# A hybrid attention layer on one core: the closing stage joins attention's block, and GpSimd makes some of its operands during the memory heads

## The chip, the core and the metric

The kernel runs on one core of a Trainium2 chip. The core has engines that run side by side, each with its own list of instructions: TensorE (PE in the rows, with its weight loads as PEld), VectorE (DVE), ScalarE (ACT), GpSimd (POOL) and SyncE (SP), which here only starts DMA transfers. Engines wait for each other by semaphores. The metric is the device time of one execution in microseconds (us), the median of several runs.

## What is computed

One decoder layer over 4096 tokens of width 1024, in float32, cut to what matters here:

```python
u = rms_norm(h, pre_norm); proj = u @ w_in              # one input projection
oa = banded_attention(window 128, sinks)                 # heads A
ob = weighted sum of three dilated attentions            # heads B
sc = einsum('bshd,bmhd->bhsm', qc * scale, mk)           # heads C: 4 heads, 256 memory tokens
oc = einsum('bhsm,bmhd->bshd', softmax(sc), mv)
y = concatenate([oa * silu(ga), ob * silu(gb), oc * silu(gc)]) 
y = einsum('bse,ed->bsd', y, w_out)                      # output projection, 1024 x 1024
h = h + rms_norm(y, post_norm)
```

The change concerns the end of heads C and the last two lines.

## The kernel before, in words

There are three stages, each a block of its own: `project_stage`, `attend_stage` and `finish_stage`. Where one block ends, every engine waits until all engines have come to the end of theirs, and only then goes on: this is the meeting.

**Attention.** Heads run in the order B, A, C. A head is taken in two phases (two halves of the tokens). The four memory heads (C) make eight phases of eight slots each. In a slot TensorE makes scores (lines 1360 and 1361), VectorE adds a mask and takes the negated maximum (1462), ScalarE makes the exponentials (1628); a phase later VectorE scales them (1551, in place in SBUF), TensorE transposes them (1431), ScalarE copies the transposes out of PSUM (1652), TensorE multiplies with the values (1415), and VectorE multiplies by the gate (1606), which raises the phase's `done_sem`. After the last phase's scores there is one more round, without new scores, of 15 slots. In it `begin_closing_scalar` and `begin_closing_vector` put the first work of the closing stage between the slots. All orders are written out by hand: an engine's instructions run in the order in which the program lists them.

**Closing.** The output projection takes 16 pairs of token tiles (256 tokens each). For each pair seven products (j = 0 to 6) of quarter matrices are made, a scheme of Strassen's kind with seven products in place of eight. Each operand is split into a high part (rounded to the matmul's float32r) and a low part (what is left), and each product is 12 matmuls of 512 columns: high by high, high by low, low by high for four blocks k (lines 1980 to 1982 and 2305 to 2307). `START` gives the order for the first pair: 2, 0, 3, 1, 4, 5, 6. For every j the weights' parts must be made once. `w_sums[1]` is the weight difference of product 2, `b11` (a quarter of the weights) that of product 0.

- Products 2 and 0 of the first pair are made at the end of attention's block (`BEGUN` = 2). Their weight parts come from VectorE (`w2_hi`, `w2_lo`, lines 1841 to 1848; `w0_lo`, 1857 and 1860) and ScalarE (`w0_hi`, 1817 and 1819) in the last round.
- Then the meeting (line 1884), and then `finish_stage`. For j = 3, 1, 4, 5, 6 ScalarE makes the weights' high part (2148) and the high part of y (2158), VectorE the low parts (2080 and 2214), and TensorE waits for both. From j = 4 on a product also waits for a `join` (2222, 2230, 2234), in which VectorE adds up what earlier products left in PSUM.
- After that come the pairs. A pair's first four products need y's parts of this pair, its products 4 to 6 also the pair's three joins. In the loop VectorE joins pair i just before it makes the parts of pair i + 1. Each token tile ends with the norm: `norm` on VectorE (2239 to 2255) with a square root on ScalarE (2165).

GpSimd does little in attention: it starts seven transfers of weights, each as soon as a phase has been done.

```python
                if n == 0 and late(i):
                    pe.wait_ge(normed, 2 * i - 2)
                if j >= 4:
                    pe.wait_ge(joined, 3 * i + j - 3)
```

Of the kernel before, what the change touches and what calls it, by code (L numbers as in the profile page):

```python
# [27 lines left out]
P = 128  # L28
# [1671 lines left out]
def attend_stage(nc, io, sc, early, probs, ahead):  # L1700

    with ExitStack() as ctx:
# [103 lines left out]
        def begin_closing_scalar(act, i):  # L1806
# [18 lines left out]
        def begin_closing_vector(dve, i):  # L1825
# [4 lines left out]
            w2, parts = ahead.w_sums[1], slice(0, half // 2)  # L1830
            if i in (5, 7, 10):
                parts = slice(half // 2, half)
# [5 lines left out]
            if i == 4:  # L1838
                dve.wait_ge(ahead.w_sums_moved, 128)
                dve.wait_ge(C.scores_ready, C.TOTAL)  # L1840
                nc.vector.tensor_copy(ahead.w2_hi[:, parts, :], w2[:, parts, :])
            if i == 5:
                nc.vector.tensor_copy(ahead.w2_hi[:, parts, :], w2[:, parts, :]).then_inc(ahead.w2_hi_ready, 1)
            if i == 6:
                dve.wait_ge(ahead.w2_hi_ready, 1)
                nc.vector.tensor_tensor(ahead.w2_lo[:, parts, :], w2[:, parts, :], ahead.w2_hi[:, parts, :].bitcast(F32), ALU.subtract)
            if i == 7:
                nc.vector.tensor_tensor(ahead.w2_lo[:, parts, :], w2[:, parts, :], ahead.w2_hi[:, parts, :].bitcast(F32),
                                        ALU.subtract).then_inc(ahead.w_lo_ready, 1)
# [5 lines left out]
            if i == 9:  # L1855
                dve.wait_ge(ahead.w_hi_ready, 1)
                nc.vector.tensor_tensor(ahead.w0_lo[:, parts, :], ahead.b11[:, parts, :], ahead.w0_hi[:, parts, :].bitcast(F32),
                                        ALU.subtract)
            if i == 10:
# [24 lines left out]
        with nc.Block() as block:  # L1884
            @block.sync
            def _(sp):
# [79 lines left out]
                for s in range(2):  # L1966
                    C.store(3, s)
# [55 lines left out]


def finish_stage(nc, io, sc, out, ahead):

# [438 lines left out]
```

## Time and profile before

| | us |
|---|---|
| three runs, median (lowest to highest) | 2151.91 (2147.87 to 2163.85) |
| the profiled execution, its own time | 2153.32 |
| its span, first to last instruction | 2151.2 |
| TensorE busy | 2048.5 (95%) |
| VectorE busy | 1559.8 (73%) |
| ScalarE busy | 1347.5 (63%) |
| GpSimd busy | 115.2 (5%) |

The profiled execution took 2.1 us outside its span, and it lies 1.4 us above the median of the runs. A profile row of instructions gives the start in us from the span's start, the duration, the engine, the line in the kernel, the operation, what it writes and reads, the shape, a count where equal ones follow each other, and in brackets how long the engine had been idle and what ended that. Durations of neighbours overlap a little, so the pitch from start to start is what an instruction costs in a row. The closing stage's tiles carry the name of the place they lie in: `f_ps` are the products in PSUM, `parts_hi` and `parts_lo` are y's parts, `far_and_middle_values` holds `w2_hi`, and `w_hi` in a row of before is `w0_hi`.

### The profile page before, as it was taken

The page shows a single profiled execution, that of the slowest core. Times are in us where ns is not written, and L with a number is a line of the kernel's source. Part 1 is how long each engine was busy: PE and PEld are TensorE (multiplying, and loading weights), DVE is VectorE, ACT ScalarE, POOL GpSimd, SP SyncE. Part 2 cuts the span into 40 slices and gives each one's busy share as a digit, 9 for nine tenths or more (in the row PEclk, how much of TensorE's full clock was granted, in tenths as well). Part 3 has the DMA queues.
Part 4 walks back from the last instruction along what each step waited for, and adds up shares of the span by engine and source line. Part 5 has one row for each costly group of instructions (what it writes and reads, how often), then busy time and mean ns, then how long its engine had stood idle before and what let it go on. Part 6 is the DMA issues. An engine that isn't in the chain of part 4 may idle for free. (4 is left out here: it accounts for less than half of the span.)

```text
span 2151.2 us, 39357 instructions
## 1 busy us (share of the span) xinstructions
PE 2048.5 (95%) x12892; PEld 1723.5 (80%) x12892; DVE 1559.8 (73%) x4414; ACT 1347.5 (63%) x3522; POOL 115.2 (5%) x116
## 2 busy tenths in 40 slices
PE   5999899999999999999899999999999999899998
PEld 4787778888888888888788888888788888688886
DVE  6564674546654574446589899899799998888886
ACT  7454454554554464343699899899699997533333
POOL 1232310000000000001100000000000000000000
PEclk7999999999999999999889999899899999999999
DMA  4576576776476667588876596696869896345543
GB/s 158 154 232 212 181 232 174 228 247 208 157 228 207 225 205 220 187 291 276 210 148 135 121 178 129 123 183 123 166 155 219 228 258 184 105 163 169 175 160 113
DMA packets 351736, 401.40 MB, mean 187 GB/s; under 512 B 105616, under 2 KB 255248, under 8 KB 346688
## 3 DMA queue, kind: packets, MB, share of 16 engines
q1 hardware_dynamic: 343120, 364.80, 61.5%
q0 software_dynamic: 8432, 34.30, 5.0%
q8 instruction: 97, 1.59, 0.3%
q14 instruction: 87, 0.71, 0.1%
HBM read 255.62 MB, written 143.39 MB: 185 GB/s over the span
## 5 line engine op out<-in xcount | busy, mean ns | idle before, releaser
L854 PE MATMUL p_ps<-p_u_hi,p_w_hi 128*128 128x512 f32 x1344 | 535.5, 398 | 27.8 <-DVE p_p_c L739 10.5
L856 PE MATMUL p_ps<-p_u_hi,p_w_lo 128*128 128x512 f32 x1344 | 527.0, 392 | 0.0
L855 PE MATMUL p_ps<-p_u_lo,p_w_hi 128*128 128x512 f32 x1344 | 526.6, 392 | 0.0
L570 DVE TENSOR_TENSOR p_w_lo<-p_w_raw,p_w_hi 128x512 fp32r<-128x512 f32 x336 | 248.0, 738 | 329.2 <-ACT p_w_hi L423 327.7
L1628 ACT ACTIVATE probs<-probs,a_stat 128x256 f32<-128x256 f32 (+1 forms) x896 | 435.6, 494 | 39.4 <-DVE a_stat L1462 37.0
L423 ACT ACTIVATE p_w_hi<-p_w_raw 128x512 fp32r<-128x512 f32 x336 | 210.7, 627 | 332.0 <-PE p_ps L856 304.6
L854 PEld LDWEIGHTS p_ps<-p_u_hi,p_w_hi 128*128 128x128 f32 x1344 | 254.4, 189 | 87.8 <-DVE p_u_lo L577 12.6
L856 PEld LDWEIGHTS p_ps<-p_u_hi,p_w_lo 128*128 128x128 f32 x1344 | 254.1, 189 | 54.4
L855 PEld LDWEIGHTS p_ps<-p_u_lo,p_w_hi 128*128 128x128 f32 x1344 | 254.7, 189 | 50.3
L1462 DVE CUSTOM_DVE_ANT_0 probs<-a_ps_s,fixed 128x256 f32<-128x256 f32 (+1 forms) x704 | 251.5, 397 | 50.9 <-PE a_ps_s L1361 48.2
L1431 PE MATMUL a_ps_t<-fixed,probs 128*128 128x128 f32 x1660 | 262.7, 280 | 25.7 <-ACT a_pT L1652 18.0
L1551 DVE TENSOR_SCALAR probs<-probs,a_coef 128x256 f32<-128x256 f32 (+1 forms) x896 | 264.2, 340 | 3.0
L1652 ACT ACTIVATE a_pT<-a_ps_t 128x512 f32<-128x512 f32 (+1 forms) x412 | 232.6, 566 | 19.2 <-PE a_ps_t L1431 19.1
L1415 PE MATMUL a_ps_o<-a_pT,a_v 128*64 128x128 f32 x3320 | 239.8, 284 | 0.0
L1360 PE MATMUL a_ps_s<-k_hi,q 128*128 128x256 f32 (+1 forms) x672 | 218.0, 343 | 11.2 <-PEq L266 4.8
L1431 PEld LDWEIGHTS a_ps_t<-fixed,probs 128*128 128x128 f32 x1660 | 194.9, 144 | 42.0 <-DVE probs L1551 27.8
L1415 PEld LDWEIGHTS a_ps_o<-a_pT,a_v 128*64 128x64 f32 x3320 | 184.5, 139 | 37.1 <-issue 35.1
L1361 PE MATMUL a_ps_s<-k_lo,q 128*128 128x256 f32 (+1 forms) x672 | 192.3, 303 | 0.0
L1628 ACT ACTIVATION_READ_ACCUMULATOR probs<-probs,a_stat 128x1 f32 x896 | 180.1, 201 | 0.0
L1360 PEld LDWEIGHTS a_ps_s<-k_hi,q 128*128 128x128 f32 x672 | 138.0, 205 | 41.2 <-issue 31.3
L1361 PEld LDWEIGHTS a_ps_s<-k_lo,q 128*128 128x128 f32 x672 | 139.0, 207 | 0.0
L2305 PE MATMUL f_ps<-f_w_hi,parts_hi 128*128 128x512 f32 x304 | 120.1, 395 | 8.8 <-DVE parts_lo L2214 5.2
(234 smaller groups left out, 2799.5 us busy)
## 6 DMA issues: line engine op xcount, KB each, us to landing
p_w_raw<-in_w_in SPq DMA_DIRECT2D x156, 256.0 KB, 3.7
p_w_raw<-scratch_w_s SPq DMA_DIRECT2D x144, 256.0 KB, 3.6
scratch_qk_hi<-p_out_a SPq DMA_DIRECT2D x80, 256.0 KB, 4.0
scratch_qk_lo<-p_out_b SPq DMA_DIRECT2D x80, 256.0 KB, 4.1
a_v<-scratch_v SPq DMA_DIRECT2D x40, 512.0 KB, 7.9
scratch_gate<-p_out_a SPq DMA_DIRECT2D x64, 256.0 KB, 3.9
scratch_v<-p_out_a SPq DMA_DIRECT2D x256, 64.0 KB, 2.2
a_gate<-scratch_gate SPq DMA_DIRECT2D x64, 256.0 KB, 5.9
```

What stands on the lines that cost most here:

```text
L570: nc.vector.tensor_tensor(w_lo[:, m % 3, :, :], w_raw[:, entry(j, g), :, :], w_hi[:, m % 3, :, :].bitcast(F32), ALU.subtract).then_inc(w_l ...
L854: nc.tensor.matmul(bank, hi, u_hi[j][:, k, :], start=j < 2 and k == 0, stop=False, skip_group_check=True)
L855: nc.tensor.matmul(bank, hi, u_lo[j][:, k, :], start=False, stop=False, skip_group_check=True)
L856: last = nc.tensor.matmul(bank, lo, u_hi[j][:, k, :], start=False, stop=k == KH - 1, skip_group_check=True)
L1360: nc.tensor.matmul(out, w, keys_of(keys_hi, u), start=True, stop=False)
L1361: last = nc.tensor.matmul(out, w, keys_of(keys_lo, u), start=False, stop=True)
L1415: last = nc.tensor.matmul(place_of(ps_o[j * HD:(j + 1) * HD, bank % 2, :], u), v[name][:, half, tile, :], pT[:, e % 4, j, at * P:(at + 1) ...
L1431: last = nc.tensor.transpose(ps_t[:, e % 2, j, at * P:(at + 1) * P], probs[:, s, 2 * e + j, at * P:(at + 1) * P], ident[:])
L1462: last = nc.vector.tensor_tensor_reduce(out=probs[:, s, 2 * slot + j, a:], in0=ps_s[:, slot % NS, j, a:], in1=masks[u.kind][:, a:], scale= ...
L1551: last = nc.vector.tensor_scalar(place, place, coef[:, s, u.column:u.column + 1], None, ALU.mult)
L1628: last = nc.scalar.activation(place, place, ACT.Exp, scale=-1.0, bias=stat[:, s, 0, u.column:u.column + 1], accum_out=stat[:, s, 1, u.colu ...
L1652: nc.scalar.activation(pT[:, e % 4, :, a[0]:], ps_t[:, e % 2, :, a[0]:], ACT.Copy).then_inc(turned_copied, 1)
```

## The change

It does four things.

1. `finish_stage` becomes `closing`, whose programs each engine runs straight after attention's rounds in the same block. The meeting is gone; what it guarded is now guarded by semaphores (`C.turned`, `C.values_done`).
2. `w2_hi`, `w2_lo` and `w0_hi` are made by GpSimd, in 12 instructions of 128x512 each, among the phases of the memory heads. VectorE keeps `w0_lo`, a little earlier in the last round.
3. ScalarE takes a square root of a constant before the weights of product 1, which loads its table there.
4. The joins of the second pair (i = 1) move ahead of the norm of the first pair's second tile.

Two functions cut to their core; line breaks and names otherwise as in the code:

```diff
-def finish_stage(nc, io, sc, out, ahead):
+def closing(nc, io, sc, out, ahead, ctx, C):
...
     def w_low(dve, j):
-        dve.wait_ge(w_hi_ready, START.index(j))
+        dve.wait_ge(w_hi_ready, START.index(j) - 1)
...
     # ScalarE
     def pair(i, b, more):
-        if not isinstance(i, int) or i > 0:
+        if not isinstance(i, int) or i > 1:
             copy(i, b)
...
         square(o[:, b, 1, 0:CHUNK], 2)
+        if isinstance(i, int) and i == 0:
+            copy(1, 1)
         root(i, 1)
     for j in START[BEGUN:]:
-        if j in (1, 3, 6):
+        if j == 3:
+            act.wait_ge(C.turned, C.TOTAL)
             act.wait_ge(ahead.w_sums_moved, 128)
+        if j == 1:
+            nc.scalar.activation(ss[:, 0, 4:5], ahead.ident[:, 0:1], ACT.Sqrt).then_inc(first_rooted, 1)
+            act.wait_ge(first_rooted, 1)
+            act.wait_ge(C.values_done, C.TOTAL)
...
     # VectorE
     def pair(i, b, more):
-        if not isinstance(i, int) or i > 0:
+        if not isinstance(i, int) or i > 1:
             for step in range(3):
                 join(i, b, step)
...
             for j in range(4, NM):
                 low(i + 1, 1 - b, j)
+        if isinstance(i, int) and i == 0:
+            for step in range(3):
+                join(1, 1, step)
         norm(i, b, 1)
...
 def begin_closing_scalar(act, i):
-            if i == 5:
-                act.wait_ge(ahead.w_loaded, 16 * KD + 48)
-                act.wait_ge(groups[1].values_done, groups[1].TOTAL)
-            if 5 <= i < 8:
-                nc.scalar.activation(ahead.w0_hi[:, i - 5, :], ahead.b11[:, i - 5, :], ACT.Copy)
-            if i == 8:
-                nc.scalar.activation(ahead.w0_hi[:, 3, :], ahead.b11[:, 3, :], ACT.Copy).then_inc(ahead.w_hi_ready, 1)
...
 # GpSimd
-                for n in range(3):
-                    pool.wait_ge(C.done_sem, (1 + n) * NC)
-                    load_w(n)
+                def w2_high(k):
+                    nc.gpsimd.tensor_copy(ahead.w2_hi[:, k, :], ahead.w_sums[1][:, k, :]).then_inc(ahead.w2_ready, 1)
+                def w2_low(k, done):
+                    pool.wait_ge(ahead.w2_ready, done)
+                    nc.gpsimd.tensor_tensor(ahead.w2_lo[:, k, :], ahead.w_sums[1][:, k, :], ahead.w2_hi[:, k, :].bitcast(F32),
+                                            ALU.subtract).then_inc(ahead.w2_ready, 1)
+                def w0_high(k):
+                    nc.gpsimd.tensor_copy(ahead.w0_hi[:, k, :], ahead.b11[:, k, :]).then_inc(ahead.w0_hi_ready, 1)
+                pool.wait_ge(C.done_sem, NC)
+                load_w(0)
...
+                w2_high(0)
+                w2_high(1)
+                pool.wait_ge(C.done_sem, 2 * NC)
+                load_w(1)
+                w2_high(2)
+                w2_low(0, 1)
+                pool.wait_ge(C.done_sem, 3 * NC)
+                load_w(2)
+                w2_low(1, 2)
+                pool.wait_ge(C.done_sem, 4 * NC)
+                w2_low(2, 3)
+                pool.wait_ge(ahead.w_loaded, 16 * KD + 48)
+                w0_high(0)
+                pool.wait_ge(C.done_sem, 5 * NC)
+                w0_high(1)
+                w0_high(2)
+                pool.wait_ge(C.done_sem, 6 * NC)
+                w0_high(3)
+                pool.wait_ge(C.scores_ready, C.TOTAL)
+                w2_high(3)
+                w2_low(3, 7)
```

Where instructions move, first on GpSimd, from the last of the old loads to the end of attention's block (`far_and_middle_values` is `w2_hi`, `w_sum` holds `w_sums[1]` and then `w2_lo`, `w_hi` is `w0_hi`):

```order
-L2010 DMA probs<-in_w_out 128x4x512 x3
-L1884 UNCONDITIONAL_BRANCH
+L2272 UNCONDITIONAL_BRANCH
+L2280 DMA w_sum<-scratch_w_sums 128x2048 x4
+L2286 DMA probs<-in_w_out 128x4x512
+L2293 CAST far_and_middle_values<-w_sum 128x512 x2
+L2286 DMA probs<-in_w_out 128x4x512
+L2293 CAST far_and_middle_values<-w_sum 128x512
+L2297 TENSOR_TENSOR w_sum<-w_sum,far_and_middle_values 128x512
+L2286 DMA probs<-in_w_out 128x4x512
+L2297 TENSOR_TENSOR w_sum<-w_sum,far_and_middle_values 128x512 x2
+L2301 CAST w_hi<-probs 128x512 x4
```

Casts and subtractions now stand between and behind the three loads; a last cast and a last subtraction of `w2` follow behind these rows.

Next on ScalarE, at the seam between attention's last round and the closing stage; first before the change, then with it (`f_w_hi`, then `w_hi`, are the weights' high parts):

```order
L1823 ACTIVATE parts_hi<-probs 128x512
L1652 ACTIVATE a_pT<-a_ps_t 128x512 x2
L1884 UNCONDITIONAL_BRANCH
L2142 UNCONDITIONAL_BRANCH
L2148 ACTIVATE f_w_hi<-w_sum 128x2048
L2158 ACTIVATE parts_hi<-probs 128x512
L2148 ACTIVATE f_w_hi<-w_sum 128x2048
```

```order
L2104 ACTIVATE parts_hi<-probs 128x512
L1652 ACTIVATE a_pT<-a_ps_t 128x512 x2
L1809 ACTIVATE w_hi<-w_sum 128x2048
L1819 ACTIVATE parts_hi<-probs 128x512
L1861 ACT_TABLE_LOAD
L1861 ACTIVATE ss<-fixed 128x1
L1809 ACTIVATE w_hi<-w_sum 128x2048
```

The meeting's branches are gone, so the last copy of a transpose is followed at once by the high parts for product 3, and a table load stands ahead of those for product 1.

Last on VectorE, in the first pair, from the sum of its second tile's first half on; first before the change, then with it:

```order
L2270 TENSOR_TENSOR probs<-probs,f_ps 128x512
L2214 TENSOR_TENSOR parts_lo<-probs,parts_hi 128x512 x3
L2239 TENSOR_TENSOR f_ss<-f_ss 128x1
L2241 TENSOR_SCALAR f_ss<-f_ss 128x1
L2243 RECIPROCAL f_ss<-f_ss 128x1
L2246 SCALAR_TENSOR_TENSOR probs<-probs,f_ss 128x1024
L2255 TENSOR_TENSOR probs<-probs 128x1024
L2222 TENSOR_TENSOR probs<-probs,f_ps 128x512
```

```order
L1937 TENSOR_TENSOR probs<-probs,f_ps 128x512
L1881 TENSOR_TENSOR parts_lo<-probs,parts_hi 128x512 x3
L1889 TENSOR_TENSOR probs<-probs,f_ps 128x512
L1897 TENSOR_TENSOR probs<-probs,f_ps 128x512
L1901 TENSOR_TENSOR probs<-probs,f_ps 128x512
L1906 TENSOR_TENSOR ss<-ss 128x1
L1908 TENSOR_SCALAR ss<-ss 128x1
```

The joins of pair 1 (2222 before, 1889 to 1901 now) stood behind the norm and now stand ahead of it.

## Rows read from the trace of the kernel before

**Rows 1.** Timeline, TensorE: start us, us, engine, line, op, out<-in, count [idle before <-releaser].
```profile
1820.70 0.66 PE L1431 MATMUL a_ps_t<-fixed,probs 128*128 128x128 f32 x4 [1.00 <-DVE probs L1551]
...
1823.18 0.50 PE L1980 MATMUL f_ps<-far_and_middle_values,parts_hi 128*128 128x512 f32 x1
...
1834.11 0.70 PE L2305 MATMUL f_ps<-f_w_hi,parts_hi 128*128 128x512 f32 x1 [5.19 <-DVE parts_lo L2214]
...
1850.10 0.39 PE L2305 MATMUL f_ps<-w_hi,parts_hi 128*128 128x512 f32 x1
...
1864.40 0.47 PE L2305 MATMUL f_ps<-f_w_hi,parts_hi 128*128 128x512 f32 x1 [3.26 <-DVE probs L2222]
...
1874.29 0.39 PE L2305 MATMUL f_ps<-w_hi,parts_hi 128*128 128x512 f32 x1
```

**Rows 2.** Stretches: length; PE, PEld, DVE, ACT, POOL busy; PEclk; DMA share; GB/s.
```profile
1834.10:1837.60 3.50, 3.49 (x9) 2.73 (x10) 3.50 (x3) 3.50 (x4) 0.00 (x0) 0.52 0.00 0
...
1864.40:1868.70 4.30, 4.30 (x12) 3.40 (x13) 4.20 (x7) 1.07 (x2) 0.00 (x0) 0.60 0.92 297
...
1885.50:2142.00 256.50, 255.51 (x1128) 211.33 (x1126) 211.60 (x358) 98.92 (x240) 0.00 (x0) 1.00 0.47 157
```

**Rows 3.** Timeline, ScalarE, at and behind the meeting.
```profile
1829.22 1.91 ACT L2148 ACTIVATE f_w_hi<-w_sum 128x2048 fp32r<-128x2048 f32 x1 [7.23 <-PEq L1884]
...
1853.57 1.28 ACT L2165 ACT_TABLE_LOAD   x1
```

**Rows 4.** Timeline, VectorE, the sixth phase's last gate product, and the last round.
```profile
1806.87 0.69 DVE L1606 TENSOR_TENSOR a_gate<-a_ps_o,a_gate 128x512 f32<-128x512 f32 x1
...
1814.38 0.68 DVE L1841 CAST far_and_middle_values<-w_sum 128x1024 fp32r<-128x1024 f32 x1
...
1817.24 1.21 DVE L1846 TENSOR_TENSOR w_sum<-w_sum,far_and_middle_values 128x1024 fp32r<-128x1024 f32 x1
```

**Rows 5.** Timeline, VectorE, closing stage.
```profile
1831.16 2.29 DVE L2080 TENSOR_TENSOR f_w_lo<-w_sum,f_w_hi 128x2048 fp32r<-128x2048 f32 x1 [4.64 <-ACT f_w_hi L2148]
...
1847.05 0.69 DVE L2214 TENSOR_TENSOR parts_lo<-probs,parts_hi 128x512 fp32r<-128x512 f32 x1
...
1860.29 0.16 DVE L2239 TENSOR_TENSOR f_ss<-f_ss 128x1 f32<-128x1 f32 x1
...
1863.57 0.68 DVE L2222 TENSOR_TENSOR probs<-probs,f_ps 128x512 f32<-128x512 f32 x1
...
1871.77 0.69 DVE L2267 TENSOR_TENSOR probs<-probs,f_ps 128x512 f32<-128x512 f32 x1 [1.01 <-PE f_ps L2307]
...
1882.75 0.69 DVE L2222 TENSOR_TENSOR probs<-probs,f_ps 128x512 f32<-128x512 f32 x1 [0.34 <-PE f_ps L2307]
```

**Rows 6.** Timeline, GpSimd, elementwise work of the projection stage.
```profile
9.01 1.26 POOL L943 TENSOR_TENSOR p_w_raw<-p_w_raw 128x512 f32<-128x512 f32 x1 [8.55 <-DMA p_w_raw<-in_w_in]
...
50.74 2.14 POOL L943 TENSOR_TENSOR p_w_raw<-p_w_raw 128x512 f32<-128x512 f32 x1 [36.59 <-DMA p_w_raw<-in_w_in]
...
1019.66 2.29 POOL L996 CAST q<-q 128x512 fp32r<-128x512 f32 x4 [3.07 <-DMA q<-scratch_qk_lo]
```

**Rows 7.** Timeline, VectorE, beside the second of them.
```profile
51.68 0.69 DVE L736 TENSOR_TENSOR p_ps<-p_ps,p_p_c 128x512 f32<-128x512 f32 x1
52.28 1.16 DVE L570 TENSOR_TENSOR p_w_lo<-p_w_raw,p_w_hi 128x512 fp32r<-128x512 f32 x1
```

**Rows 8.** One phase of the memory heads as a stretch, columns as in rows 2.
```profile
1769.40:1781.60 12.20, 12.20 (x134) 10.84 (x131) 11.42 (x52) 11.95 (x43) 0.75 (x1) 1.00 1.07 300
```

**Rows 9.** Timeline, VectorE: one wait in the memory heads.
```profile
1789.42 0.69 DVE L1606 TENSOR_TENSOR a_gate<-a_ps_o,a_gate 128x512 f32<-128x512 f32 x1 [2.38 <-DMA a_gate<-scratch_gate]
```

**Rows 10.** Timeline, TensorE: products with values around that wait.
```profile
1787.38 1.09 PE L1415 MATMUL a_ps_o<-a_pT,a_v 128*64 128x128 f32 x16
...
1790.42 1.09 PE L1415 MATMUL a_ps_o<-a_pT,a_v 128*64 128x128 f32 x16
...
1795.10 1.09 PE L1415 MATMUL a_ps_o<-a_pT,a_v 128*64 128x128 f32 x16
```

More of the change, by code:

```diff
@@ L1702, in attend_stage, with attend_and_finish @@
+def attend_and_finish(nc, io, sc, out, early, probs, ahead):
     with ExitStack() as ctx:
@@ L1837, in begin_closing_vector @@
                 nc.vector.tensor_tensor(s2, s1, a11, ALU.subtract).then_inc(ahead.summed, 1)
-            if i == 4:
-                dve.wait_ge(ahead.w_sums_moved, 128)
+            if i in (5, 6):
+                parts = slice(0, half // 2) if i == 5 else slice(half // 2, half)
+                dve.wait_ge(ahead.w0_hi_ready, half)
                 dve.wait_ge(C.scores_ready, C.TOTAL)
-                nc.vector.tensor_copy(ahead.w2_hi[:, parts, :], w2[:, parts, :])
-            if i == 5:
-                nc.vector.tensor_copy(ahead.w2_hi[:, parts, :], w2[:, parts, :]).then_inc(ahead.w2_hi_ready, 1)
+                low = nc.vector.tensor_tensor(ahead.w0_lo[:, parts, :], ahead.b11[:, parts, :], ahead.w0_hi[:, parts, :].bitcast(F32),
+                                              ALU.subtract)
             if i == 6:
[L1845 to L1849, printed above, removed]
+                low.then_inc(ahead.w_lo_ready, 1)
             if i == 8:
@@ L1867, in begin_closing_vector @@
             if i == 12:
-                dve.wait_ge(ahead.w_lo_ready, 2)
+                dve.wait_ge(ahead.w_lo_ready, 1)
                 nc.vector.tensor_tensor(s3, a11, a21, ALU.subtract).then_inc(ahead.summed, 1)
@@ L1882, in rounds @@
             round_(None, c, b, d)
+        after = closing(nc, io, sc, out, ahead, ctx, groups[2])
         with nc.Block() as block:
@@ L1967, in _ @@
                     C.store(3, s)
+                after.sync(sp)
             @block.tensor
@@ L1974, in _ @@
                 for n, (j, bank, w_hi, w_lo) in enumerate(((2, 1, ahead.w2_hi, ahead.w2_lo), (0, 0, ahead.w0_hi, ahead.w0_lo))):
-                    pe.wait_ge(ahead.w_lo_ready, n + 1)
+                    if j == 2:
+                        pe.wait_ge(ahead.w2_ready, 8)
+                    else:
+                        pe.wait_ge(ahead.w_lo_ready, 1)
                     pe.wait_ge(ahead.y_lo_ready, n + 1)
@@ L1984, in _ @@
                     last.then_inc(ahead.multiplied, 1)
+                after.tensor(pe)
             @block.vector
@@ L1989, in _ @@
                 rounds(dve, vector_round, lambda g: g.vector_parts(dve))
+                after.vector(dve)
             @block.scalar
@@ L1994, in _ @@
                 rounds(act, scalar_round, lambda g: g.scalar_parts(act))
+                after.scalar(act)
             @block.gpsimd
@@ L2015, in _ @@
                     load_sum(n)
-                for n in range(3):
-                    pool.wait_ge(C.done_sem, (1 + n) * NC)
-                    load_w(n)
+                def w2_high(k):
[8 more added lines that the diff above has]
+                load_w(0)
+                pool.wait_ge(ahead.w_sums_moved, 128)
+                pool.wait_ge(A.values_done, A.TOTAL)
+                w2_high(0)
[19 more added lines that the diff above has]
+                w2_low(3, 7)
                 for g in (B, A):
@@ L2351, in build @@
         probs = ctx.enter_context(nc.sbuf_tensor("probs", [P, 2, B_UNITS, 2 * P], F32))
+        with ExitStack() as places:
+            w_lo = places.enter_context(nc.sbuf_tensor("w_lo", [P, 7 * KD // 2, CHUNK], F32R))
+            w_hi = places.enter_context(nc.sbuf_tensor("w_hi", [P, 7 * KD // 2 - 1, CHUNK], F32R))
+            ss = places.enter_context(nc.sbuf_tensor("ss", [P, 2, 6], F32))
         room = probs[:, :, 0:2 * B_UNITS // 3, :].rearrange("p s u n -> p s (u n)")
@@ L2373, in build @@
             y_loaded=[sem(f"y_loaded{b}") for b in range(2)], x_loaded=[sem(f"x_loaded{b}") for b in range(2)])
-        attend_stage(nc, io, sc, early, probs, ahead)
-        finish_stage(nc, io, sc, out, ahead)
+        attend_and_finish(nc, io, sc, out, early, probs, ahead)
 def residue(n):
```

502 lines of the change are left out of this document (241 added, 261 removed).

## The prediction

> **What bounds the kernel now.** I read TensorE's timeline first, at the seam between the memory heads and the closing stage, and then what the other engines did there. TensorE is busy for 95% of the span, so a gain must come out of the places where it waits. In the closing stage's long run it makes 1128 matmuls in 255.51 us [rows 2], 0.2265 each: a product of 12 costs 2.72 us, a pair of seven products 19.03. Measured by that, two places lose time.
>
> The first pair starts at 1823.18 with the two products made inside attention's block, and the second pair starts at 1850.10 [rows 1]: 26.92 us for 19.03 of work, 7.89 lost. Most is the wait of 5.19 until 1834.11. ScalarE had been idle for 7.23 us until TensorE came to the meeting [rows 3], and only then could it make the parts for product 3, which VectorE must finish. Behind the wait the granted clock reads 0.52 for 3.5 us [rows 2], about the lower of the two levels (1.2 of 2.4 GHz).
>
> The second pair takes from 1850.10 to 1874.29 [rows 1], 24.19 us, 5.16 lost: a wait of 3.26 for the pair's first join (line 2222), and a clock of 0.60 for 4.3 us behind it [rows 2]. VectorE came late to that join: it had done the norm of the first pair's second tile just before, from 1860.29 to 1863.57, 3.28 us [rows 5].
>
> A third, smaller wait lies in the last round of the memory heads: 1.00 us for VectorE's scaling [rows 1].
>
> **The meeting goes.** ScalarE's 7.23 us of idling began at 1821.99, behind its last copy of a transpose: now it makes the parts for product 3 from there on. To say how much that brings, I follow VectorE, the engine with the most to do here.
>
> VectorE's last round loses two casts of 0.6 (pitch; 0.68 shown) and two subtractions of 1.1 (1.21 shown) that stood ahead of its last scalings [rows 4], 3.5 us, and gets the two subtractions of `w0_lo` ahead of them, 2.3. So the last scaling comes 1.2 us earlier, which covers TensorE's wait of 1.00 [rows 1]. Product 2 then starts at 1822.2. Its operands come from GpSimd, whose last three instructions follow the sixth phase, whose last gate product ends at 1807.5 [rows 4], and need some 2.4 us; 12 us are to spare.
>
> Behind the last values, which end where product 2 starts, VectorE makes the last gate product (line 1606, 0.69 [rows 4], some 0.6 of pitch) and is free at 1822.9. ScalarE is free 1.0 earlier than before, at 1821.0, and takes 1.8 for the first high parts (pitch of the 1.91 row [rows 3]): 1822.8. So VectorE's chain for products 3, 1, 4, 5, 6 starts at 1822.9 and not at 1831.16 [rows 5]. It ran without a gap until 1847.05, 15.9 us. It gets one wait: ScalarE now has the table load, 1.28 [rows 3], and a root ahead of the parts for product 1, which puts them at about 1826.6, where VectorE wants them at 1825.7: 0.9. The chain ends at 1822.9 + 15.9 + 0.9 = 1839.7, and TensorE's seventh product, which waits for it, ends 2.72 later, at 1842.5. Without waits TensorE would be there at 1822.2 + 19.03 = 1841.2. So 1.3 us of waits are left, in pieces under 1 us before products 5 and 6. The second pair starts at 1842.5 in place of 1850.10: **7.6 gained**.
>
> **The joins of the second pair.** Before, the first join started 32.41 us after the chain (1863.57 - 1831.16 [rows 5]). The norm of 3.28 no longer stands ahead, nor does the table load of 1.28; the 0.9 is added: 1822.9 + 32.41 - 3.28 - 1.28 + 0.9 = 1851.7, done at 1852.3. TensorE asks for it four products into the pair, at 1842.5 + 10.9 = 1853.4. The wait and its slow clock, 5.16, go. The price is that the norm now stands ahead of what VectorE does next. The third pair's first join started at 1882.75, 51.59 after the chain's start [rows 5]. Take off the table load and the two waits for TensorE in that stretch (1.01 and 0.34), add 0.9 and some 0.3 of waiting for product 3 in the moved joins: 1822.9 + 51.59 - 1.28 - 1.35 + 1.2 = 1873.1, done at 1873.7. TensorE asks at 1842.5 + 19.03 + 10.9 = 1872.4 and waits 1.3. From then on VectorE has time over (211.60 busy of 256.50 [rows 2]) and the loop runs as before. The third pair ends at 1881.9 in place of 1874.29 + 19.03 = 1893.3: **11.4 gained** in all.
>
> **GpSimd among the memory heads.** This term speaks against the change. A subtraction of 128x512 took GpSimd 1.26 us alone, a cast 0.57 (2.29 for four) [rows 6]; the eight casts and four subtractions make 9.6. In the memory heads TensorE has no gap: busy for 12.20 us of 12.20, VectorE for 11.42 [rows 8]. Do the two engines hold each other up? In the projection stage one subtraction took 2.14 in place of 1.26 [rows 6], and beside it VectorE's addition with an input in PSUM took 0.69, one with both inputs in SBUF 1.16 [rows 7], where pitches of 0.6 are usual. So there is a hold, for some forms. No row of before shows the form that counts here, the scaling in SBUF (line 1551, two in each slot), beside GpSimd's work.
>
> The Trainium skill ("SBUF — State Buffer", section "Who interferes with whom") says that GpSimd and VectorE share a pair of ports as an exclusive lock for a whole instruction, that instructions such as `tensor_scalar` can take it, and that one with at most one SBUF input outside the two-port modes does not; rows 7 agree. By that rule the scaling is held by what is left of a GpSimd instruction, and if each hits it fully, this is the case of 4.1 us below.
>
> What does a hold cost? One wait of VectorE in this stage is on record, 2.38 us for a gate [rows 9]. TensorE's groups of values were 3.04 us apart, and then 4.68 [rows 10]: it lost 1.64, so 0.74 was taken up. The twelve instructions come in six bursts, one behind each of the phases 1 to 6, of 1.14, 1.83, 1.26, 1.83, 1.14 and 2.40 us. If all of it holds VectorE and each burst has 0.74 taken up, 0.40 + 1.09 + 0.52 + 0.40 + 1.66 = 4.1 reach TensorE; the fourth burst runs ahead of that gate wait and hides in it. The lower bound is nothing, the upper 9.6. I take half of the 4.1, **2.0**, because VectorE's other work in a slot (lines 1462 and 1606) reads PSUM, like the instruction that rows 7 show unheld.
>
> **Sum.** 11.4 - 2.0 = 9.4. The profiled execution took 2153.3, which gives 2143.9; the median of the runs lies 1.4 lower: 2151.9 - 9.4 = 2142.5. The transfers stay where they were: the loads on GpSimd's queue still follow their phases, and none has more than one burst ahead of it; SyncE's stores lose only the meeting.
>
> **Rivals.**
> - *GpSimd hides entirely and the new waits are shorter*: 11.4 to 12.7 gained (12.7 without the third pair's 1.3), 2139.2 to 2140.5. For it: VectorE has 0.8 us free in a phase [rows 8]. Against: ScalarE has as little as TensorE.
> - *GpSimd holds VectorE more*: from 4.1 up to all 9.6 on the path, 1.8 to 7.3 gained, 2144.6 to 2150.1. For it: the rows with 1.16 and 2.14. Against: the 0.74.
> - *The clock falls again*: TensorE's left waits of 1.3 each drop it as those of 5.19 and 3.26 did. Behind 3.26 it cost 5.16 - 3.26 = 1.9; twice that leaves 5.6 gained, 2146.3. Against: the wait of 1.00 shows no slow matmul behind it (a group of four took 0.66 [rows 1]).
> - *Slower*: GpSimd's instructions cost much more on these tiles than on the projection's, and hold VectorE as long. The six bursts at k times the price put about 9.6k - 4.5 on the path; from k = 1.7 on this eats the 11.4, at k = 3 it gives 2151.9 - 11.4 + 24 = 2164. Against it: every clean row of the projection stage is near 1.26.
> - *The meeting's wait stays as another*: VectorE's chain, not the meeting, is the limit already. Then only the start at 1822.9 would count; it is in the sum.
>
> **Chances.** The forecast, 7.3 to 11.4 gained, 2140.5 to 2144.6: 0.52. GpSimd hidden: 0.18. Held more: 0.18. Clock: 0.07. Slower: 0.05. The range leaves out the last and takes in the scatter of the runs at the fast end (the lowest lies 4 below the median): 2137 to 2150. A per cent is 21.5 us, about what a measurement of this kernel can tell from no change, since its three runs span 16. Nothing that I can sum reaches 21.5 of gain, so faster by over 1% has 0.04, within 1% 0.93, slower 0.03.
>
> **What would show it.** In the changed profile TensorE's wait ahead of product 3 should be gone and the clock 1.0 from the first product on; the table load stands before the weights of product 1; no wait ahead of the second pair's fifth product; one of about 1 us in the third pair. The memory heads' phases should stay at 12.2 us, with scalings here and there longer by up to 1.2. If phases are longer by 2 us, GpSimd was priced too low; if the low clock shows in the first pairs, the waits that are left are the cause; if TensorE waits over 2 us before products 5 or 6, VectorE's chain started later than 1822.9.

## The result, and the profile after

The changed kernel takes 2137.22 us, the median of 13 runs (2131.08 to 2140.76); 13 runs of the kernel before, beside it, have the median 2149.25. The medians lie 12.0 us apart. The ratio on record, taken over the runs, is 0.9934, 95% interval 0.9919 to 0.9950: 14.2 us faster, 10.7 to 17.4. So it is faster by 0.6 to 0.7%, inside the forecast's "within 1%" and just inside its range, but 5.3 us below the 2142.5 forecast, and the 9.4 us forecast as the gain lie below that interval.

Read against [rows 1]: TensorE's waits in the closing stage, from the waits view (engine, tile, line, who was waited for: us in total, times, longest), and the rows of its timeline where product 2, the second pair, the third pair and the third pair's fifth product start.

```profile
PE f_ps L1974 <- DVE probs L1889: 1.3, 1, 1.3
PE f_ps L1974 <- DVE probs L1901: 0.5, 1, 0.5
PE f_ps L1974 <- DVE probs L1897: 0.4, 1, 0.4
```

```profile
1817.09 0.50 PE L2253 MATMUL f_ps<-far_and_middle_values,parts_hi 128*128 128x512 f32 x1
...
1837.87 0.39 PE L1974 MATMUL f_ps<-w_hi,parts_hi 128*128 128x512 f32 x1
...
1856.91 0.39 PE L1974 MATMUL f_ps<-w_hi,parts_hi 128*128 128x512 f32 x1
...
1869.25 0.50 PE L1974 MATMUL f_ps<-w_hi,parts_hi 128*128 128x512 f32 x1 [1.30 <-DVE probs L1889]
```

The wait of 5.19 and the wait of 3.26 are gone. The first pair takes 20.78 us from product 2 on (26.92 before), the second 19.04 (24.19), and the third has the new wait of 1.30. Three stretches of the same execution, one for each pair, answer to [rows 2] (columns as there):

```profile
1817.00:1837.80 20.80, 19.93 (x88) 15.61 (x85) 19.97 (x21) 14.19 (x17) 0.00 (x0) 1.00 0.20 56
1837.80:1856.80 19.00, 19.00 (x86) 15.73 (x85) 16.89 (x30) 8.31 (x21) 0.00 (x0) 1.00 0.38 124
1856.80:1877.50 20.70, 19.40 (x86) 15.73 (x85) 17.96 (x32) 8.71 (x22) 0.00 (x0) 1.00 0.65 213
```

The granted clock is 1.00 in all three, where [rows 2] had 0.52 and 0.60. On ScalarE and VectorE the chain for product 3 starts where TensorE starts product 2 (timelines, to be read against [rows 3, 5]):

```profile
1815.79 1.90 ACT L1809 ACTIVATE w_hi<-w_sum 128x2048 fp32r<-128x2048 f32 x1
...
1818.23 1.28 ACT L1861 ACT_TABLE_LOAD   x1
```

```profile
1818.07 2.28 DVE L1744 TENSOR_TENSOR w_lo<-w_sum,w_hi 128x2048 fp32r<-128x2048 f32 x1
...
1821.72 2.29 DVE L1744 TENSOR_TENSOR w_lo<-w_sum,w_hi 128x2048 fp32r<-128x2048 f32 x1 [0.76 <-ACT w_hi L1809]
```

In the memory heads GpSimd works and VectorE's scaling (line 1551, a pair of which takes 0.61 otherwise) waits. Timelines of both engines, behind the first, second and third phase:

```profile
1741.04 1.25 POOL L2293 CAST far_and_middle_values<-w_sum 128x512 fp32r<-128x512 f32 x2
...
1753.21 0.62 POOL L2293 CAST far_and_middle_values<-w_sum 128x512 fp32r<-128x512 f32 x1
1753.79 1.29 POOL L2297 TENSOR_TENSOR w_sum<-w_sum,far_and_middle_values 128x512 fp32r<-128x512 f32 x1
...
1766.05 1.30 POOL L2297 TENSOR_TENSOR w_sum<-w_sum,far_and_middle_values 128x512 fp32r<-128x512 f32 x1
```

```profile
1741.10 1.34 DVE L1551 TENSOR_SCALAR probs<-probs,a_coef 128x256 f32<-128x256 f32 x2
...
1753.29 2.21 DVE L1551 TENSOR_SCALAR probs<-probs,a_coef 128x256 f32<-128x256 f32 x2
...
1766.08 1.69 DVE L1551 TENSOR_SCALAR probs<-probs,a_coef 128x256 f32<-128x256 f32 x2
```

Eight pairs are held, by 6.6 us together. Six of them end some 0.1 to 0.4 behind the end of GpSimd's burst; the two behind the fifth and the sixth phase (0.97 and 0.96) get through behind the burst's first cast. The forms that read PSUM (lines 1462 and 1606) are not held: none of theirs is more than 0.01 longer than before, and r6 below shows both inside GpSimd's instructions.

**Two stretches for all kernels.** The runs of one kernel span 10 to 30 us, so single steps are read from the traces. I cut each trace at two marks. The first is GpSimd's first load of `b11`, which follows the end of the memory heads' first phase; the second is TensorE's first product of 2. Stretch A lies between the marks (the rest of the memory heads and the last round), stretch B runs from the second mark to the end of the span. Of the kernel before, of the same kernel run again, and of the kernel after, as stretches (columns as in [rows 2]; A, then B):

```profile
1745.29:1823.18 77.89, 75.40 (x810) 65.55 (x807) 71.48 (x291) 70.98 (x227) 2.29 (x3) 1.00 0.81 220
1823.18:2151.20 328.02, 308.99 (x1346) 254.35 (x1344) 267.36 (x437) 128.85 (x293) 0.00 (x0) 0.98 0.44 146
```

```profile
1726.85:1803.44 76.59, 75.22 (x810) 65.53 (x806) 71.47 (x291) 71.03 (x227) 2.29 (x3) 1.00 0.80 223
1803.44:2129.90 326.46, 307.97 (x1346) 253.88 (x1344) 267.07 (x437) 128.87 (x293) 0.00 (x0) 0.98 0.45 146
```

```profile
1740.27:1817.09 76.82, 75.88 (x811) 65.53 (x807) 75.92 (x290) 70.89 (x224) 12.49 (x15) 1.00 0.81 225
1817.09:2135.40 318.31, 305.99 (x1346) 251.86 (x1344) 264.65 (x434) 127.88 (x294) 0.00 (x0) 0.99 0.46 150
```

The first mark lies at 1745.29 and at 1726.85 in two executions of the same kernel: what comes ahead of it, which the change does not touch, scatters by 18 us, and A + B only from 405.9 to 403.05. The stretches ahead of the mark in these two executions:

```profile
0.00:1745.29 1745.29, 1664.15 (x10742) 1403.61 (x10744) 1220.93 (x3688) 1147.62 (x3003) 112.93 (x113) 0.97 0.71 193
0.00:1726.85 1726.85, 1650.94 (x10742) 1392.81 (x10744) 1219.55 (x3688) 1146.93 (x3003) 114.38 (x113) 0.98 0.72 195
```

TensorE is busy for 13.2 us more with the same 10742 matmuls, at a mean granted clock of 0.97 in place of 0.98; VectorE and ScalarE are busy for about as long in both. So 13 of the 18 us lie in slower matmuls. All kernels, with their times and the ratio to the kernel before on the same chip, where before has the median 2149.25 (after), 2151.78 (r1 to r4), 2148.95 (r5 to r8) and 2150.31 (r9 to r12):

| kernel | A | B | A + B | median us | ratio, 95% interval |
|---|---|---|---|---|---|
| before | 77.89 | 328.02 | 405.9 | 2149.25 | 1 |
| before, again (r5) | 76.59 | 326.46 | 403.1 | 2150.19 | 1.0003, 0.9973 to 1.0033 |
| after | 76.82 | 318.31 | 395.1 | 2137.22 | 0.9934, 0.9919 to 0.9950 |
| after, again (r1) | 77.54 | 318.27 | 395.8 | 2139.91 | 0.9947, 0.9922 to 0.9972 |
| after, third (r9) | 76.59 | 318.29 | 394.9 | 2138.44 | 0.9966, 0.9945 to 0.9987 |
| meeting back (r2) | 77.37 | 325.76 | 403.1 | 2149.26 | 1.0016, 0.9992 to 1.0040 |
| joins back (r3) | 77.71 | 319.30 | 397.0 | 2142.19 | 0.9952, 0.9930 to 0.9974 |
| meeting and joins back (r10) | 77.09 | 326.73 | 403.8 | 2150.02 | 1.0000, 0.9981 to 1.0019 |
| parts back (r4) | 76.52 | 319.92 | 396.4 | 2141.89 | 0.9958, 0.9936 to 0.9979 |
| early table load out (r7) | 77.67 | 317.96 | 395.6 | 2137.44 | 0.9934, 0.9910 to 0.9958 |
| GpSimd's work four times (r6) | 86.51 | 318.34 | 404.9 | 2144.40 | 0.9975, 0.9952 to 0.9998 |
| subtractions in quarters (r11) | 77.52 | 318.32 | 395.8 | 2140.66 | 0.9951, 0.9931 to 0.9970 |
| joins of all pairs ahead (r8) | 77.15 | 315.81 | 393.0 | 2138.15 | 0.9954, 0.9936 to 0.9972 |
| the same, again (r12) | 77.51 | 315.86 | 393.4 | 2135.13 | 0.9951, 0.9929 to 0.9972 |

B repeats to 0.07 us where nothing in it was changed (318.27 to 318.34 in five traces of the kernels with the change); in the two of before it differs by 1.6, and A differs by 1.1 among the nine traces with GpSimd's work once and whole. One of r2's 12 runs, at 2170.66 us with a granted clock of 0.962 where the others have 0.969 and more, is left out of its median and ratio.

### The profile page after: what moved, and what is told of

It is laid out like the page before. It is cut to its first block, busy times and chain, and to the rows that moved or that the text cites. A ratio compares the mean times of both kernels' runs of the same rounds, so it can differ in the third digit from the quotient of the medians.

```text
span 2135.4 us, 39355 instructions
## 1 busy us (share of the span) xinstructions
PE 2040.4 (96%) x12892; PEld 1716.3 (80%) x12892; DVE 1559.2 (73%) x4410; ACT 1346.5 (63%) x3519; POOL 125.1 (6%) x128
## 4 chain that ended last, share of the span: by engine, by line
PE 33%; DVE 8%; ACT 5%; issue 2%; DMA 2%; SPq 0%; DVEq 0%; ACTq 0%
PE a_ps_o L1415 7%; PE a_ps_t L1431 6%; PE f_ps L1974 4%; PE f_ps L1976 4%; PE f_ps L1975 4%; PE a_ps_s L1360 4%; ACT probs L1628 3%; PE a_ps_s L1361 3%; DVE probs L1462 3%; DVE probs L1551 2%; DVE probs L1582 1%; DMA q<-scratch_qk_lo 1%; ACT a_pT L1652 1%; DMA scratch_y<-a_gate 1%; DMA a_gate<-scratch_gate 1%
## 5 line engine op out<-in xcount | busy, mean ns | idle before, releaser
L1551 DVE TENSOR_SCALAR probs<-probs,a_coef 128x256 f32<-128x256 f32 (+1 forms) x896 | 270.1, 345 | 3.0
L1974 PE MATMUL f_ps<-w_hi,parts_hi 128*128 128x512 f32 x364 | 142.0, 390 | 2.2 <-DVE probs L1889 1.3
L1976 PE MATMUL f_ps<-w_hi,parts_lo 128*128 128x512 f32 x364 | 141.7, 389 | 0.0
```

The source lines that it names most:

```text
L1551: last = nc.vector.tensor_scalar(place, place, coef[:, s, u.column:u.column + 1], None, ALU.mult)
```

## The experiments

All start from the changed kernel and undo or alter one part, unless said otherwise.

### The kernels again: r1, r5, r9

> The changed kernel once more, with a profile, to see what repeats. Theory A (the change acts only from the memory heads on; what its first profile showed in front of them, 5 us, is scatter between executions): from the end of phase 1 of the memory heads to the end of the span 395 us again (395.1 before in the changed kernel's profile, 405.9 in that of the kernel before), while the end of phase 1 itself lies anywhere from 1737 to 1747; ratio to the kernel before 0.994 to 0.996. Rival B (the change also shortens something ahead of the memory heads): phase 1 ends near 1740 again, and the ratio stays at 0.993 or under.

> The kernel before once more, with a profile. Theory A (scatter ahead of the memory heads): from the end of their phase 1 to the end of the span 406 us again, the end of phase 1 itself anywhere from 1737 to 1747. Rival B (the change shortens something ahead of them): phase 1 ends near 1745 again.

> The changed kernel on another chip. Theory S (the stretches account for the change, and what lies ahead of the memory heads only scatters): from the end of the memory heads' first phase to the end of the span 395.1 to 395.8, as in the two traces at hand, 9.0 below the mean of the two traces of before (405.9 and 403.05); the time 9 below before's median, give or take 4, since the medians scatter. Theory L (the change also moves something ahead of the memory heads): the same stretch, but a time 12 to 14 below, and the mark of the first phase's end again earlier than before's.

By the ratios, after is 11.4 and 7.3 us faster than before on two more chips (11.9 by the medians on each), with B at 318.27 and 318.29. The expectations for r1 held, and r9 came out 0.2 below the stretch expected for it. Those for r5 missed: 403.1 where 406 was expected, and the first mark at 1726.85, outside 1737 to 1747. Before, run again, shows in its waits the two of [rows 1] nearly unchanged, but not the same clock behind them. Waits, and the stretches behind the first and behind the second wait:

```profile
PE f_ps L2305 <- DVE parts_lo L2214: 5.2, 1, 5.2
PE f_ps L2305 <- DVE probs L2222: 3.1, 1, 3.1
PE a_ps_t L1431 <- DVE probs L1551: 1.0, 1, 1.0
```

```profile
1814.40:1819.60 5.20, 5.19 (x12) 4.14 (x13) 5.20 (x4) 5.20 (x6) 0.00 (x0) 0.50 0.00 0
1844.60:1848.90 4.30, 4.21 (x19) 3.50 (x20) 4.20 (x7) 0.98 (x2) 0.00 (x0) 1.00 0.89 272
```

Behind 5.19 the clock stays at the lower level for 5.2 us instead of 3.5; behind 3.09 it does not fall at all, where [rows 2] show 0.60 behind 3.26. The second pair takes 22.40 here and 24.19 in the trace that the prediction read. So 1.8 of the 5.16 that it booked for that pair belong to one execution. The first pair takes 27.12 here and 26.92 there.

### The meeting back: r2

```diff
-                after.vector(dve)        # so for all four engines
+        with nc.Block() as block:
+            block.vector(after.vector)
```

> The closing programs stand in a block of their own again, so that the meeting is back; GpSimd's parts, the early table load and the moved joins stay. Theory A (the meeting is the largest term): TensorE waits some 5 us ahead of product 3 and shows the low clock behind it, from phase 1 to the end 401 to 402.5 us, 6 to 7.3 us more than with the change. Rival C (VectorE's chain is the limit, whatever lets it start): under 3 us more.

B grows by 7.45, and TensorE waits for product 3 as before:

```profile
PE f_ps L1974 <- DVE parts_lo L1881: 5.2, 1, 5.2
PE f_ps L1974 <- DVE probs L1889: 1.3, 1, 1.3
```

This is the largest part of the gain, and a little more than the 6 to 7.3 us expected. The time is 9.4 above that of after on the same chip (2149.26 against 2139.91), and level with before.

### The second pair's joins back: r3, and with the meeting: r10

```diff
-            if not isinstance(i, int) or i > 1:
+            if not isinstance(i, int) or i > 0:
                 for step in range(3):
                     join(i, b, step)
...
-        if isinstance(i, int) and i == 0:
-            for step in range(3):
-                join(1, 1, step)
```

(ScalarE's copies for them likewise; r10 has this edit and that of r2. So r10 keeps the early table load beside GpSimd's work, which its expectation leaves out.)

> The joins of the second pair stand behind the norm of the first pair's second tile again, all else as in the change. Theory A: that join ends 3.3 us later, at a point where TensorE had 1.0 to spare, so a wait of about 2.4 us in the second pair, 1.7 of slow clock behind it if the clock falls, and the third pair's wait of 1.3 gone: 1 to 3 us more than with the change, 396 to 398 from phase 1 to the end. Rival: the whole loss of the second pair in the kernel before, 5.2 us.

> The meeting and the order of the joins as before; only GpSimd's work among the memory heads is kept. Theory S: first phase to product 2 some 77.4 (as in the other kernels with that work), product 2 to the end 326.5 to 328.0 as before; so 404 to 405.5, and the time equals before's within 4 us. If the order of the joins matters only behind the meeting, VectorE's wait ahead of the second pair's fifth product is 3 again. Theory L: the time is over 5 us off before's although the two stretches are not.

B grows by 1.0, from 318.3 to 319.30, as the expectation has it (1 to 3), not by the 3.9 (5.16 less 1.3) that the prediction booked for the norm and the table load together. The wait of the second pair returns, shorter and without a slow clock; TensorE's row and the stretch behind it, of r3:

```profile
1860.35 0.47 PE L1969 MATMUL f_ps<-w_hi,parts_hi 128*128 128x512 f32 x1 [2.35 <-DVE probs L1887]
```

```profile
1860.30:1864.60 4.30, 4.25 (x19) 3.55 (x20) 4.20 (x7) 1.02 (x2) 0.00 (x0) 1.00 0.85 268
```

It is shorter than before's 3.26 and 3.09, but not because the meeting is gone: with the meeting back too, r10, it is 2.33. Rows of r10, VectorE behind the table load, and TensorE where the second pair starts and where it waits:

```profile
1835.49 2.29 DVE L1744 TENSOR_TENSOR w_lo<-w_sum,w_hi 128x2048 fp32r<-128x2048 f32 x1 [1.08 <-ACT w_hi L1809]
```

```profile
1851.65 0.39 PE L1969 MATMUL f_ps<-w_hi,parts_hi 128*128 128x512 f32 x1
...
1865.02 0.47 PE L1969 MATMUL f_ps<-w_hi,parts_hi 128*128 128x512 f32 x1 [2.33 <-DVE probs L1887]
```

The early table load makes VectorE wait 1.08 in its chain, and the first pair takes 28.18 (from product 2 at 1823.47) where before's two traces have 26.92 and 27.12. TensorE so comes to the second pair 1.1 to 1.3 later, and the join, which no longer has the table load in the norm ahead of it, only 0.3 later (the wait ends 41.55 behind product 2, in before 41.22 and 41.25). By these rows it is the table load's place that shortens the wait. The third pair then has no wait: the move trades 2.35 for 1.30. In r10 the joins are again worth 1.0 (326.73 against 325.76), and the meeting 7.4 (326.73 against 319.30). The two parts add up. What is left between r10 and before, GpSimd's work and the early table load, is within the scatter of before's own two traces, in A and in B; r10's 403.8 lies just below the 404 to 405.5 expected.

### The parts back on VectorE and ScalarE: r4

`begin_closing_scalar`, `begin_closing_vector` and GpSimd's program as in the kernel before, the rest as after.

> The parts of the second weight difference and the first weights' high parts are made by VectorE and ScalarE in the last round again; GpSimd only loads; no meeting, joins moved, table early, as in the change. Theory A: no scalings held in the memory heads, TensorE's wait of 1.0 for a scaling in the last round back, VectorE's chain starts 2 to 3 us later against TensorE's first product and the waits ahead of the seventh product grow by that: 1.5 to 3.5 us more from phase 6 to the end than with the change. Rival D (GpSimd's work costs in the memory heads what it saves behind them): within 0.5 us of the change from phase 1 to the end.

```profile
PE f_ps L1974 <- DVE probs L1889: 1.8, 2, 1.3
PE a_ps_t L1431 <- DVE probs L1551: 1.0, 1, 1.0
PE f_ps L1974 <- DVE probs L1901: 0.5, 1, 0.5
PE f_ps L1974 <- DVE parts_lo L1881: 0.4, 1, 0.4
```

The wait of 1.0 in the last round returns, product 3 waits for its parts (0.4), and the first pair takes 1.6 longer: B is 319.92. A is 76.52, the shortest, since GpSimd holds nobody. So moving the parts to GpSimd is worth 1.6 in B and costs 0.1 to 1.2 in A; it brings about 1 us.

### GpSimd's work four times: r6

```diff
                 def w2_high(k):
+                    for _ in range(3):
+                        also(nc.gpsimd.tensor_copy(ahead.w2_hi[:, k, :], ahead.w_sums[1][:, k, :]))
```

(So for every cast and for three of the four subtractions. The repeats only do work again: casts into the same place, subtractions into a buffer that is overwritten later. A semaphore orders them.)

> As the change, but eleven of GpSimd's twelve instructions run four times (the last subtraction once): 45 in place of 12, about 34 us of GpSimd's time in place of 10, in the same six bursts. Theory A (GpSimd holds VectorE's scalings, 0.7 us of a burst is taken up, the rest reaches TensorE): the six phases of the memory heads become 12.5 to 14.5 us long, 5 to 10 us more than with the change. Rival E (the holds do not reach TensorE at all): under 1 us more.

```profile
1737.85:1824.36 86.51, 77.51 (x811) 65.67 (x807) 86.26 (x290) 71.32 (x222) 38.76 (x48) 1.00 0.73 197
```

GpSimd is busy for 38.76 in A, 26.3 more than in after, VectorE for 86.26, 10.3 more, and A is 9.2 longer than the mean of the kernels with the work once (77.3): a third of an added us reaches TensorE. That is within theory A's 5 to 10. The timelines show how:

```profile
1754.49 4.02 POOL L2307 TENSOR_TENSOR w_hi<-w_sum,far_and_middle_values 128x512 fp32r<-128x512 f32 x3
```

```profile
1754.20 1.76 DVE L1551 TENSOR_SCALAR probs<-probs,a_coef 128x256 f32<-128x256 f32 x2
1756.57 2.09 DVE L1551 TENSOR_SCALAR probs<-probs,a_coef 128x256 f32<-128x256 f32 x2
...
1758.93 0.41 DVE L1462 CUSTOM_DVE_ANT_0 probs<-a_ps_s,fixed 128x256 f32<-128x256 f32 x1
...
1759.28 0.68 DVE L1606 TENSOR_TENSOR a_gate<-a_ps_o,a_gate 128x512 f32<-128x512 f32 x1
```

Two pairs of scalings are held in one burst of GpSimd, and get through between its instructions; VectorE's work on PSUM goes on in the meantime. The last two rows fall within the subtraction that ends the burst (1758.60 to 1759.88), but for the last 0.1 us, and take no longer than in before (0.41 to 0.43 and 0.68 to 0.69). B is unchanged: GpSimd's parts are still in time.

### The subtractions in quarters: r11

```diff
-                    nc.gpsimd.tensor_tensor(ahead.w2_lo[:, k, :], ...).then_inc(ahead.w2_ready, 1)
+                    for at in range(0, 512, 128):
+                        ins = nc.gpsimd.tensor_tensor(ahead.w2_lo[:, k, at:at + 128], ...)
+                    ins.then_inc(ahead.w2_ready, 1)
```

> The changed kernel with each of GpSimd's four subtractions cut into four of 128x128; the casts stay whole. If GpSimd holds VectorE's scaling for what is left of one whole instruction (at most some 1.3 now), pieces of some 0.35 to 0.4 should let the scaling in: the scalings of 2.21, 1.69 and 1.65 fall to 1.0 or below, and first phase to product 2 falls from 77.3 (mean) towards 75.5 to 76.5. If the hold is a slowing that lasts as long as GpSimd works, whatever the pieces, the held scalings stay at 1.6 and above in sum and the stretch stays at 76.8 to 77.7 or grows with GpSimd's longer work.

```profile
1768.04 1.76 POOL L2298 TENSOR_TENSOR w_sum<-w_sum,far_and_middle_values 128x128 fp32r<-128x128 f32 x4
...
1779.49 1.92 POOL L2298 TENSOR_TENSOR w_sum<-w_sum,far_and_middle_values 128x128 fp32r<-128x128 f32 x4 [9.70 <-DVE a_gate L1606]
```

```profile
1768.08 1.87 DVE L1551 TENSOR_SCALAR probs<-probs,a_coef 128x256 f32<-128x256 f32 x2
...
1779.33 0.81 DVE L1551 TENSOR_SCALAR probs<-probs,a_coef 128x256 f32<-128x256 f32 x2
1780.75 0.81 DVE L1551 TENSOR_SCALAR probs<-probs,a_coef 128x256 f32<-128x256 f32 x2
```

Neither theory holds for all bursts. In two of the four the pair waits until the last quarter is done (1.87 here, 2.42 a phase earlier); in the other two it is let in (0.81, 1.01 in place of 1.65, 1.64). Four quarters take 1.76 to 1.92 in place of 1.30, and A is 77.52, no better. What decides between the two behaviours stays open; after itself shows both, with pairs of casts (1.34 behind the first phase, 0.97 behind the fifth).

### The table load: r7; and the joins of every pair: r8, r12

r7 leaves out ScalarE's early root, so that the table loads with the first norm, as before the change. r8 and r12 load the table in the last round, and put every pair's joins where the change puts those of the second.

> As the change without the early square root: the table is loaded at the first norm again. Theory A: VectorE's wait of 0.76 in its chain goes, the waits ahead of products 5 and 6 (0.40 and 0.47) shrink to nearly nothing, the first norm ends 0.9 later, which the second pair has to spare: 0 to 0.9 us less than with the change from phase 1 to the end. Rival: the later norm makes the second or third pair wait more, 0.5 us more or above.

> As the change, with two alterations: the joins of every pair stand ahead of the norm of the second tile of the pair before it (in the change only those of the second pair), and the root that loads ScalarE's table stands in the last round of the memory heads, behind the last exponentials. Theory A: the third pair's wait of 1.3 us goes and most of the 0.87 ahead of products 5 and 6: 1.5 to 2.2 us less than with the change from phase 1 to the end, no wait of TensorE over 0.3 us in the closing stage. Rival: the norms come too late in the loop, and TensorE waits for them in each pair: slower than the change.

> The kernel with the joins of every pair ahead of the norm and the root's table loaded in the last round. Theory S: 393.0 from the first phase's end to the span's end, 2.5 below the changed kernel beside it, no wait over 0.5 in the closing stage; the time 2 to 3 below the changed kernel's on the same chip, within the scatter of the medians of some 3. If what the joins save comes back further on, product 2 to the end is 317 or more.

Without the early load TensorE's wait before product 5 goes, the first pair takes 0.86 less, the second and third 0.23 more each: B is 0.35 shorter. So theory A holds but for product 6, whose wait of 0.47 stays. With the joins moved, the early load costs a little more than it brings. r8 has one wait in the whole of B:

```profile
PE f_ps L1967 <- DVE probs L1897: 0.4, 1, 0.4
```

Its B is 2.5 below that of after, in both runs, a little more than the 1.5 to 2.2 expected. The time can't tell: r12 is 3.3 below r9 on the same chip, and the intervals of the ratios overlap. By the traces it is the shortest of all.

## Why the prediction was wrong, and what of it held

The order of events came out as predicted, with the waits where they were put. What failed are three steps. The first is a term of the sum, the second pair's joins: 5.16 less 1.3 was booked, the pair's loss in before is 3.4 when run again, and the order of the joins alone is worth 1.0 (r3, r10). The second is the level that the sum was taken from, 2.7 us too high. The third is the sentence that a per cent, 21.5 us, is about what a measurement can tell from no change, drawn from three runs that span 16: with 13 runs of each kernel the interval of the ratio is 3.4 us to either side, and the gain lies clear of no change.

**The sum against the traces.** The forecast was 9.4. A + B has the mean 404.5 in the two traces of before and 395.3 in the three of after: 9.2 gained, and 0.3 more outside the span (1.8 in place of 2.1). That 9.2 lies so near 9.4 is in part luck. B was to shrink by 10.4 (11.4 less the 1.0 of the last round) and A to grow by 1.0 (2.0 less 1.0); in the means B shrank by 8.9 and A by 0.3, and the two misses cancel. The parts undone one by one give 7.45 (meeting), 1.0 (joins), 1.6 (parts) and -0.35 (early table load), 9.7 in B; GpSimd's work takes 0.7 back in A (77.3 against 76.55), which leaves 9.0 beside the 9.2. The steps below account for the change as it was made; the time that the runs gave is another matter, and stands last.

**The meeting** (7.6, of which 1.0 in the last round). Right. The chain starts 0.98 behind product 2 (0.7 forecast), waits 0.76 for the table load (0.9 forecast), the waits before products 5 and 6 are 0.40 and 0.47, and the first pair takes 1.75 more than its 19.03 of work (1.3 forecast). The second pair starts 20.78 behind product 2, 20.3 forecast: 6.1 gained where 6.6 were booked. Undone alone, the meeting costs 7.45, more than that, since r2's first pair has the early table load as well and takes 28.16.

**The joins** (5.16 - 1.3). The schedule came out as worked out: no wait in the second pair, 1.30 in the third. The size failed, in two ways. The 5.16 holds 1.9 of low clock from one execution, and before run again shows none behind that wait; [rows 1, 2, 5] held that one execution only. And the wait of some 3.2 that is left has two causes, which the prediction took off together: the norm ahead of the join, and the table load in the norm. Moving the table load shortens the wait to 2.3, with the meeting or without, because the first pair becomes longer, which is no gain. The order of the joins then trades 2.35 for 1.30, 1.0 in B. What it would be worth with the table load left in the norm no run shows.

**The last round** (1.0). Right: TensorE's wait for the scaling is gone in all kernels with GpSimd's parts, and back in r4.

**GpSimd** (-2.0, bounds 0 and 9.6). About right, in part by luck: the 2.0 was half of the 4.1, with no sum of its own. Without its work A is 76.52 (r4) and 76.59 (before again), 75.5 without the 1.0 just named; the nine traces with the work once and whole lie between 76.59 and 77.71, mean 77.3: it costs 1.1 to 2.2, mean 1.7. The upper part of that goes with something else. In the fourth phase VectorE waits for the gate's transfer, as in [rows 9], by an amount that differs from run to run, 1.40 in r7 (A 77.67) and none in after (76.82):

```profile
1785.57 0.69 DVE L1606 TENSOR_TENSOR a_gate<-a_ps_o,a_gate 128x512 f32<-128x512 f32 x1 [1.40 <-DMA a_gate<-scratch_gate]
```

The prediction let each burst hide 0.74. The first three bursts hold VectorE by 0.73, 1.60 and 1.08, and the ends of their phases come 0.00, 0.61 and 0.07 later, the same in every kernel with this work: up to 1.0 is taken up in each. In r6 GpSimd's busy time grew by 26.3 and VectorE's by 10.3 only: between its scalings VectorE works on PSUM, and that is not held.

The Trainium skill ("SBUF — State Buffer", section "Who interferes with whom") says that the engine that comes second on the shared ports is blocked for the other's whole instruction, and that an instruction of VectorE with at most one SBUF input outside the two-port modes is not. The trace agrees in the forms: scalings in SBUF grow from 0.61 to as much as 2.21, and those that read PSUM do not. For instructions back to back it is mixed: in after a pair waits for a cast and a subtraction together (2.21), in r11 for all four quarters in two of four bursts, and other pairs get in between.

**The rivals.** *GpSimd hides entirely* has the time that lies nearest (2139.2 to 2140.5), but its mechanism is refuted by A. *Held more*: no. *The clock falls again*: no, 1.00 behind waits of 0.40 to 1.30, and behind 2.35 in r3. *Slower*: at four times the work A is 11.0 above 75.5, where the prediction's rule (9.6k - 4.5) says 33.9; the kernel is still not slower than before. The rule counted all of GpSimd's time as held.

**The time.** The forecast of 2142.5 was 5.3 too high. Of this 2.7 is the level it started from: the median of three runs, 2151.91, where thirteen have 2149.25. The other 2.6 is what the first comparison of the medians shows beyond the sum. By the ratios the three comparisons of the same two kernels give 14.2, 11.4 and 7.3, mean 11.0; by the medians 12.0, 11.9 and 11.9; the traces give 9.5. So 1.5 to 2.4 us of the gain have no place in the two stretches. No trace shows that what lies ahead of the memory heads became shorter: the first mark lies at 1726.85 to 1746.38 in the four traces with the meeting and at 1737.85 to 1751.36 in the ten without. Whether the rest is scatter stays open.

## What to carry to other kernels

When several changes touch the same chain, undo each alone and two together before saying what a wait is due to: here the wait ahead of the second pair's joins had shrunk with the meeting back as well, so the meeting was not the cause, and the joins brought 1.0 of 9.2. Read a loss that contains a slow clock from more than one execution before it goes into a sum, and take the level from as many runs as there are. Where the runs scatter by more than the effect, cut the traces at marks on both sides of the change and compare the stretches: here the later one repeats to 0.07 us in the kernels with the change, the earlier one only to 1.1.

## What the runs showed of the hardware

- The clock behind a wait of about 3 us differs between executions of the same code: 0.60 behind 3.26 [rows 2], 1.00 behind 3.09; behind 5.2 the low level lasts 3.5 us in one and 5.2 us in another.
- GpSimd's cast and subtraction hold a scaling on VectorE that runs from SBUF to SBUF, in six of eight cases to the end of GpSimd's burst (a pair takes 1.34, 2.21 or 1.69 in place of 0.61), in two only past its first cast (0.97, 0.96). Instructions that read PSUM are not held (0.41 and 0.68 beside a subtraction of 1.28 in r6).
- Four quarters of a subtraction take GpSimd 1.76 us, the whole 1.29, and do not reliably let VectorE in between.
- Ahead of the memory heads the same 10742 matmuls keep TensorE busy for 1664.15 us in one execution and 1650.94 in another, at a mean granted clock of 0.97 and 0.98.
